# Two late inputs issued from another engine's DMA queue, and a reordered second mixer

**Profile.** The page is one execution under the profiler, slowest core; times in us unless marked ns, Lnnn a source line. Parts: engine busy times, 40 slices in busy tenths (PEclk is TensorE's granted clock), DMA queues, the critical chain, the costliest instruction groups (busy, mean ns, idle before and its releaser), DMA issues.

```text
span 482.7 us, 7659 instructions; the slowest of 8 cores (479.2 to 482.7 us)
## 1 busy us (share of the span) xinstructions
PE 462.1 (96%) x2847; PEld 377.9 (78%) x2847; DVE 349.4 (72%) x625; ACT 318.0 (66%) x536; POOL 17.6 (4%) x40
## 2 busy tenths in 40 slices
PE   6999999999999999999999999999788999999994
PEld 5887788888888899999999999999567555555431
DVE  3975643327748899999999997778776589986312
ACT  5859745142589878777676766557666599886323
POOL 5001110000102000000000000000000000000000
PEclk9899999999999999999999999999979899999998
DMA  8995015422211799995919079999985586999940
GB/s 223 337 325 160 12 43 164 115 103 88 88 45 45 261 303 344 325 293 195 276 39 292 30 224 286 334 340 318 302 272 170 142 245 201 322 318 344 337 147 22
DMA packets 30871, 101.73 MB, mean 211 GB/s; under 512 B 3489, under 2 KB 4658, under 8 KB 30834
## 3 DMA queue, kind: packets, MB, share of 16 engines
q1 hardware_dynamic: 30466, 100.37, 65.3%
q10 hardware_dynamic: 368, 0.87, 0.6%
HBM read 100.96 MB, written 0.26 MB: 210 GB/s over the span
## 4 chain that ended last, share of the span: by engine, by line
PE 73%; DVE 9%; ACT 9%; issue 4%; DMA 2%; POOL 1%; SPq 1%; POOLq 0%; ACTq 0%; DVEq 0%
PE ps L1346 17%; PE ps L1339 10%; PE ps L1340 10%; PE ps L1341 10%; PE ps L1348 8%; PE ps L1551 4%; DVE w_lo L978 4%; PE ps L1745 4%; PE ps L1591 3%; ACT w_hi L670 3%; DMA xv<-xT 2%; ACT L737 1%; POOL sbG L646 1%; PE ps L1713 1%; PE ps L1505 1%
## 5 line engine op out<-in xcount | busy, mean ns | idle before, releaser
L978 DVE TENSOR_TENSOR w_lo<-w_raw,w_hi 128x1024 fp32r<-128x1024 f32 (+2 forms) x154 | 173.3, 1150 | 37.3 <-ACT w_hi L670 36.9
L670 ACT ACTIVATE w_hi<-w_raw 128x1024 fp32r<-128x1024 f32 (+2 forms) x154 | 148.8, 994 | 40.2 <-PE ps L1341 35.9
L1346 PE MATMUL ps<-h_parts,w_hi 128*128 128x388 f32 x288 | 85.4, 366 | 0.1
L1348 PE MATMUL ps<-h_parts,w_lo 128*128 128x194 f32 x288 | 73.0, 254 | 0.0
L1348 PEld LDWEIGHTS ps<-h_parts,w_lo 128*128 128x128 f32 x288 | 55.1, 191 | 0.0
L1346 PEld LDWEIGHTS ps<-h_parts,w_hi 128*128 128x128 f32 x288 | 54.3, 189 | 0.6 <-DVE us L1152 0.6
L1346 PE MATMUL ps<-y,w_hi 128*128 128x384 f32 x176 | 50.7, 361 | 0.0
L1348 PE MATMUL ps<-y,w_lo 128*128 128x192 f32 x176 | 44.0, 250 | 0.0
L1339 PE MATMUL ps<-w_hi,h_parts 128*66 128x512 f32 (+1 forms) x102 | 42.7, 419 | 0.9 <-DVE h_parts L1016 0.6
L1339 PE MATMUL ps<-h_hi,w_hi 128*128 128x194 f32 (+1 forms) x112 | 37.6, 336 | 3.2 <-DVE h_lo L1023 3.1
L1340 PE MATMUL ps<-w_lo,h_parts 128*66 128x512 f32 (+1 forms) x102 | 39.2, 384 | 0.0
(11 more groups left out here) (249 smaller groups left out, 814.2 us busy)
## 6 DMA issues: line engine op xcount, KB each, us to landing
w_raw<-w_up SPq DMA_DIRECT2D x88, 512.0 KB, 7.3
w_raw<-w_mix SPq DMA_DIRECT2D x51, 512.0 KB, 7.2
w_raw<-w_down SPq DMA_DIRECT2D x22, 512.0 KB, 9.5
w_raw<-w_down SPq DMA_DIRECT2D x16, 384.0 KB, 6.7
w_raw<-w_down SPq DMA_DIRECT2D x16, 320.0 KB, 7.2
xv<-xT SPq DMA_DIRECT2D x3, 512.0 KB, 9.7
w_raw<-w_mix SPq DMA_DIRECT2D x4, 256.0 KB, 6.7
x<-xT SPq DMA_DIRECT2D x2, 388.0 KB, 12.4
```

The costliest lines, as they stand in the source:

```text
L670: s.activation(w_hi[split_slot(u)][:, 0:cols], w_raw[raw_slot(u)][:, 0:cols], ACT.Copy).then_inc(w_hi_ready, 1)
L978: v.tensor_tensor(w_lo[split_slot(u)][:, 0:cols], w_raw[raw_slot(u)][:, 0:cols], w_hi[split_slot(u)][:, 0:cols].bitcast(F32), ALU.subtract ...
L1346: mm(ps[:, bank, 0:2 * n], w[0], hi_lo.rearrange("p a t -> p (a t)"), start=first, stop=False, skip_group_check=True)
L1348: return mm(ps[:, bank, 0:n], w[1], hi_lo[:, 0, :], start=False, stop=last, skip_group_check=True)
```

**Starting point.**

| what | before |
|---|---|
| time, median of 3 runs | 483.37 us (482.1 to 485.98) |
| the profiled execution's own time; span of its slowest core | 484.66 us; 482.7 us |
| TensorE matmul busy, whole span | 462.1 us (96%) |
| VectorE, ScalarE busy, whole span | 349.4 us (72%), 318.0 us (66%) |
| TensorE's share of the chain that ended last | 73% |
| one `lo` of a unit (L978), mean | 1150 ns |
| one `hi` of a unit (L670), mean | 994 ns |
| bias_sb: size, issue to landing | 576 KB, 9.6 us |
| gain_sb: size, issue to landing | 256 KB, 11.0 us |

**Task.**

```python
for layer in range(2):
    h = rms_norm(x, norm_mix[layer])
    if layer == 0:
        x = x + mixer_gla_sb(h, ...)          # linear attention and stick-breaking attention
    else:
        x = x + mixer_swa(h, w_qkv, sinks, w_out, rel_bias)
    h = rms_norm(x, norm_ffn[layer])
    x = x + conv_ffn(h, w_up[layer], conv_w[layer], conv_b[layer], w_down[layer])
return rms_norm(x, norm_final)                # norm_final is the "gain row"

def mixer_swa(...):                           # 16 query heads, 4 key heads, chunks of 64
    s = q . k * D ** -0.5 + bias[t5_bucket(rel)]      # "position biases"
    p = softmax(concat([s, sink]))[..., :-1]
    return (p . v) @ w_out
```

**Change tried.** The two loads leave ScalarE's program and go into SyncE's, behind the load of unit 136, with a wait for the last square of the norm ahead of them. In `SEQ1` some steps change places. By engine:

- TensorE: `ssq` runs before u112 instead of after it, `qt0` before u114 instead of after it, `t0` after `xt` and `s1` instead of before them, `ht0` after u126 instead of before it.
- ScalarE: `qe1` before hi125, `tc0` after `exp1` and hi127, `oh` before hi128, `rms` after hi136.
- VectorE: lo124 after `ke1` and `qc1`, `pr1` before lo125 and lo126, `base` before `xe1`, `rtok` after lo136.

```diff
+BIAS_UNIT = U_UP1 + 7
...
 SEQ1 = """
-lo117 u109 u110 hi117 hi118 u111 root hi119 lo118 u112 ssq inv lo119 hi120 u113 lo120 qe0 u114 qt0 qc0 ke0 hi121 s0
-lo121 sm0 hi122 exp0 lo122 u115 pr0 hi123 lo123 u116 hi124 lo124 u117 hi125 qe1 u118 qt1 ke1 qc1 t0 xt s1 lo125 sm1
-hi126 lo126 tc0 exp1 u119 pr1 hi127 lo127 u120 ve t1 tc1 hi128 pv0 pv1 oh ol lo128 u121 hi129 u122 lo129 hi130 u123
-lo130 xe0 sq0 hi131 u124 hi132 u125 lo131 hl0 lo132 xe1 ht0 u126 hh0 hi133 u127 hi134 lo133 base u128 u129 ht1 hi135
-sq1 hh1 rms hi136 hl1 lo134 rtok lo135 lo136
+u109 u110 hi117 hi118 u111 root hi119 lo117 lo118 ssq u112 inv lo119 hi120 qe0 u113 lo120 qt0 u114 qc0 ke0 hi121 s0
+lo121 sm0 hi122 exp0 lo122 pr0 u115 hi123 lo123 u116 hi124 u117 qe1 hi125 u118 qt1 ke1 qc1 lo124 sm1 xt s1 t0 pr1
+lo125 hi126 exp1 hi127 tc0 u119 lo126 lo127 ol u120 ve t1 tc1 oh hi128 pv0 pv1 lo128 u121 hi129 u122 hi130 u123 lo129
+lo130 xe0 sq0 hi131 u124 hi132 u125 lo131 hl0 lo132 base xe1 u126 ht0 hh0 hi133 u127 hi134 u128 u129 ht1 hi135 sq1
+hh1 hi136 rms lo133 hl1 lo134 lo135 lo136 rtok
 """.split()
...
             for u in range(2, U_END):
                 unit(u)
+                if u == BIAS_UNIT:
+                    sp.wait_ge(sq_ready, 3 * KC)
+                    sp.dma_start(bias_sb[:, :, :], bias.rearrange("p (n k) -> p n k", k=P)).then_inc(bias_loaded, 16)
+                    sp.dma_start(gain_sb[:, :], gain_row).then_inc(gain_loaded, 16)
...
-            act.dma_start(bias_sb[:, :, :], bias.rearrange("p (n k) -> p n k", k=P)).then_inc(bias_loaded, 16)
-            act.dma_start(gain_sb[:, :], gain_row).then_inc(gain_loaded, 16)
-
-
             for step in SEQ1:
```

**Forecast.** TensorE was taken as the bound, stopping in the second mixer where hand-overs are late, with ScalarE late at the entry. Sum: 483.4 - 2.0 (waits) - 1.8 (clock) = 479.6 us, range 477.8 to 482.2; with the dip kept, 481.4.

**Effect.** Faster: a run takes 0.71% less time than it did.

| what | before | after |
|---|---|---|
| time, median of 12 runs | 483.83 us | 480.93 us |
| ratio after to before, 95% interval | | 0.9929 [0.9911, 0.9947] |
| span of the slowest core in the profile | 482.7 us (core 5) | 478.8 us (core 3) |
| spans of all cores in the profile | 479.2 to 482.7 us | 475.4 to 478.8 us |
| granted clock, mean of each core | 0.983 to 0.991 | 0.986 to 0.997 |

The kernel became 0.71% faster, about 3.4 us. The medians of the table differ by 2.9 us (0.60%), which lies in the same interval: they are over all twelve runs, while the ratio leaves out slow ones such as that of 542.86 us after, in which four cores had a granted clock of 0.81 to 0.86. First ScalarE's timeline after (start, length, line, operation); it answers to the earlier trace rows. The first line is the last square of the norm that opens the second mixer.

What follows compares the result with a forecast made beforehand.

Steps and rivals of the forecast that it cites:

- ScalarE is the late one: Entry of the second mixer: the gain row's issue holds ScalarE; with both loads on SyncE's queue about 2.0 us go.
- The two moves of TensorE at the entry: Entry of the second mixer: `ssq` ahead of u112 is in time for the root; u114 behind `qt0` fills the wait for k.
- Most of the low clock goes with the gaps: After the entry's gaps, clock 0.75 in the mean for 10 us: likelier than not most of the dip goes, 1.8 us.
- The second low stretch may stay: Later dip (0.83): in the strongest way to slower it grows as `ol` waits for three lows; 484.5 us with other losses.
- The later moves nearly cancel: Behind the entry: `s1` ahead of `t0` starts the second softmax 0.4 us earlier; three lows before `ol` cost about 0.3 us.
- The biases on the weights' queue stop nobody: Biases land behind the units ahead of them near 350 us; their first use leads to `t0` much later, so no delay.

**Why the prediction was right, and where a step of it was wrong.**

"The square" is here the last square of the norm that opens the second mixer, and hi117 the first step of ScalarE's chain behind it.

**Main cause.** In the kernel before ScalarE issued two loads at the entry of the second mixer, and the second, the gain row's, kept it from its next instruction: on the slowest core its issue took 2.19 us, over the cores 0.71 to 2.30 us. Everything there hangs on ScalarE in a chain (high part, root, q_tok), so TensorE waited, and after the waits its clock fell to the lower level for some microseconds. With that one issue moved 27 us down ScalarE's own program, and nothing else changed, the stretch from the square to the first hand-over of the second feed-forward took 50.8 to 50.9 us on seven of eight cores, against 52.6 to 56.7 us before and 50.5 to 50.9 us with the whole change. (These are traces of different chips; beside the kernel before on its own chip that kernel was 0.39% faster, with an interval that just reaches 1.) With two copies that made ScalarE 1.9 us late again, in the changed kernel, on the same chip, it took 52.5 to 55.0 us, and the kernel was 0.58% slower than before [0.16% to 1.0%].

**Where the 3.4 us lie**, means over the eight cores of the two profiles, worked out from the starts of the steps (7.95 us and 50.81 us are from runs in which the old order, or most of it, was kept):

| part | gain, us |
|---|---|
| ScalarE free earlier: start of hi117 after the square, 1.48 to 0.25 us | 1.23 |
| first low clock: from the first scores to the second turn, 9.32 us before, 7.95 us with the old order at clock 1.00 | 1.37 |
| second low clock, on three cores: from u121 to the first half of the output projection, 6.39 to 5.8 us | 0.6 |
| later moves of the list: 50.81 us without them, 50.51 us with them | 0.3 |
| late biases on one core of the changed kernel, 0.36 us, divided by eight | -0.05 |

The sum is 3.45 us, and 3.41 us were measured on the stretch.

**Point by point.**

- *ScalarE is the late one, held by the issue and not by the matmul that the trace names: 2.0 us.* Right. hi117 started 2.31 us after the square on the slowest core of before and 0.25 us after it in the changed kernel: 2.06 us. The trace's releaser of that idle time was a matmul of 512 columns, but with the issue gone hi117 no longer waits there at all. The Trainium skill's page "Perfetto Trace Analysis", section "DMA Instruction — HWDGE (DVE, Sync)", says that the time shown for such an issue covers the wait for the lock on the descriptor generator and all that follows until the sequencer is free for its next instruction, and holds nothing of the data's movement; the trace agrees, as hi117 starts 0.1 us behind the end of the issue (342.50 and 342.60 us).
- *The two moves of TensorE at the entry, the sum of squares ahead of u112 and the turn ahead of u114, help to fill the waits.* This step failed. With the loads moved and the old order kept, root, q_tok and first scores came 3.55, 6.20 and 8.85 us after the square, within 0.01 us the times of the whole change. u114 is done ahead of the first scores in either order; it only moves the idle time from behind the turn to ahead of it, so that one wait is left instead of two. That has a worth of its own where ScalarE is late, which the prediction did not name: with the new order and both loads still issued by ScalarE, on another chip, a core whose hi117 started 0.87 us after the square had one wait of 1.51 us, full clock and a stretch of 51.16 us; a core of the kernel before with 0.83 us had waits of 0.39 and 1.45 us, the low clock and 52.55 us. With either part of the change alone nearly all cores were without the first low clock, so the table cannot divide that row between the two; only the core whose hi117 came 1.48 us after the square had it in spite of the new order.
- *Most of the low clock goes with the gaps: 1.8 us.* Right in kind. On the slowest core the first low stretch cost 2.2 us (10.13 us from the first scores to the second turn, against 7.95 us at full clock), in the mean 1.37 us, and it went on every core. In the kernel before all eight cores had it, with waits of 0.39 to 2.01 us and 1.45 us close together; a wait of 1.45 us alone, or one of 1.27 to 1.51 us, left the clock at 1.00 behind it on all cores that had it. These are the windows of the slowest core of before:

```profile
350.00:352.00 2.00, 0.78 (x7) 0.81 (x8) 2.00 (x5) 1.98 (x3) 0.00 (x0) 0.53 1.03 381
352.00:354.00 2.00, 2.00 (x9) 1.15 (x7) 1.58 (x3) 0.44 (x1) 0.00 (x0) 0.50 1.05 338
...
358.00:362.00 4.00, 4.00 (x36) 3.76 (x35) 2.13 (x5) 2.64 (x4) 0.00 (x0) 1.00 0.77 212
```

  In this stretch the granted clock is 0.50 or 1.00 (1.2 or 2.4 GHz), and between them only where a window holds a change. The Trainium skill's page "TensorE: Matmul & The Clock Gate", Part 1, says that the gate is set by how busy the array has recently been, with half rate and full rate as the two states to be seen; the trace of this stretch agrees, since the low level came behind the waits alone. In the runs with parts of the change, on two chips, a granted clock of 0.81 stands as well, on some cores up to 3.6 us into this stretch and otherwise outside it.
- *The second low stretch may stay.* The sum put it at nothing. It was on three cores before (1.6 us each, from u121 on, the first unit of the output projection) and on none in the profile after, which is 0.6 us of the mean gain. But it showed on one core each in three of the runs with ScalarE on time, on cores that went from the first scores to the second turn at full clock, so that the change removed it is not shown.
- *The later moves nearly cancel: 0.4 us gained by scores ahead of the turn of the first softmax, 0.3 us lost by three lows ahead of `ol`, the low half of the result.* The net was 0.3 us instead of 0.1, and the terms were not as forecast. The scores ahead of that turn gave 0.1 us; 0.43 us came from the second q_tok ahead of hi125, which the prediction did not price; the way from the second scores to u121 grew by 0.24 us, half of it ahead of `oh` (the high half), where TensorE now waits 0.41 us for v, and half at `ol`, behind the three lows. With the first two moves of the entry alone the stretch was 0.3 us longer than with all.
- *The biases on the weights' queue stop nobody.* This step failed, at a small price in the changed kernel. On three cores VectorE waited for them (1.1, 0.6 and 0.1 us), and on the first of them the stretch grew from 50.51 to 50.87 us. In the old order the same wait held the second q_tok, and with only TensorE's two moves one core had the biases 12.8 us after their issue and a stretch 4.8 us longer than the cores that had them in time, with a wait of TensorE of 3.7 us and the low clock behind it. With the biases on ScalarE's queue and the gain row late there was no such wait. The queue is only part of this: SyncE issues the biases 0.37 us after the start of the square, ScalarE had issued them 0.35 us ahead of it, and no run separates these 0.7 us from the place behind the weights. The prediction had looked at the next use on TensorE and not at the steps that stand behind `exp0` in ScalarE's list.

**Why the time was off by little.** Forecast were 479.6 us, 3.8 us less than the 483.4 us then known; measured were 480.93 us, 2.9 us less by the medians and 3.4 us by the ratio, inside the range. That it came so near is in part luck. The forecast was made from the slowest core, and that core gained 6.1 us in the stretch: 2.1 us by ScalarE, 2.2 us by the first low clock, 1.6 us by the second, which the sum left out, and the rest by the order. The whole gained less because another core was then the slowest: it reaches the mixer at 342.35 us instead of 340.29 us and had lost less there before. The forecast was too small for its core and took that core's gain for that of the whole, and the two errors went against each other.

Open: why the gain row's issue took 0.71 us on one core and 2.30 us on another. It followed the biases' issue directly, with the DMA engines' busy share at 1.0; alone and later it took 0.52 to 0.55 us; on SyncE's queue, again behind the biases, 0.57 to 1.40 us. At the old place with the new order, on another chip, it took 0.52 to 0.75 us on seven cores and 1.35 us on one, again at a share near 1.0, so the place alone does not set it. Neither cause was varied by itself.

**What to carry to other kernels.**

Price a DMA issue by the time that it holds the issuing engine, and look for it where that engine begins a chain that others wait for; moving the issue to a quiet moment of the same engine did as much as giving it to another queue, and left the biases in time on every core. A wait of TensorE is to be priced with the stretch of low clock that may follow it, and waits that lie close together should be priced together: a move of work that only joins two waits into one can pay, though nothing is ready earlier. In a program on several cores compute the gain on every core: the slowest one before need not be the slowest one after.

**What the hardware showed that was not expected.**

The issue of 256 KB took 0.53 us at a quiet moment (DMA share 0.62 in the 2 us around it on one core) and up to 2.30 us right behind another one, while the 576 KB ahead of it took 0.33 to 0.35 us each time on ScalarE's queue: size alone did not set it. The same load of biases landed between 7.6 and 12.8 us after its issue on the weights' queue, and between 7.9 and 10.2 us on ScalarE's. And waits that differ little set the clock apart: 1.51 us left it alone, 2.11 us brought its mean down to 0.66 over the 5 us from 9 us after the square, and 2.38 us, on one core with ScalarE made late, left it alone again.
